# Eight samples' state updates, taken out of their own stage: outputs from turned states on TensorE, new states among MLP tiles

## The chip, the core and the metric

One core of a Trainium2 chip runs one inference step of a two-layer decoder trunk, for a prompt of 512 tokens and eight samples of one token each. The metric is device time in microseconds (us) of one launch; lower is better.

## What is computed

Layer 1 mixes time with RWKV-7: 16 heads of 64, each with a state S of 64 values by 64 keys. One token does this (cut from the reference):

```python
sa = einsum('nhij,nhj->nhi', S, -kk_t)
S = S * w_t[:, :, None, :] + sa[..., None] * (kk_t * a_t)[:, :, None, :] + v_t[..., None] * k_t[:, :, None, :]
out = einsum('nhij,nhj->nhi', S, r_t)
```

The prompt does it for 512 tokens, from a state of zeros; each of the eight samples does it for one token, from a state that is an input, and its new state is an output (`wkv_sample`). Then follow a group norm, a gate, an output projection, a squared-ReLU MLP (1024 to 4096 to 1024) and a gated embedding. All numbers are f32; the large products split each operand into a head and a rest and multiply three times.

## The kernel before

Activations lie with features on partitions and 520 columns of tokens: 512 of the prompt, then 8 of the samples (`T` = 520, `SEQ` = 512, `KC` = 8 blocks of 128 features, `HD` = `CH` = 64, `NS` = `NCH` = 8). Two heads share a block of 128 partitions, so most small products come as pairs on `half_rows`, 64 partitions each.

The work runs in blocks. All engines meet at a block's end, and within it they run their own lists and wait for each other's semaphores. Layer 1 is `mix_and_project`, `rates`, `chunks`, `sample_state`, `output`, and then `tail(1)`.

`chunks` (L2056) takes the prompt in 8 chunks of 64 tokens, software-pipelined: pass c of the loop solves chunk c's triangular system (six levels, a chain over POOL's masks, TensorE's products, ScalarE's and VectorE's copies) while `x_part`, `sa_part`, `o_part` and `s_part` apply chunk c-1 to the state. A ninth, last pass has only the latter for chunk 7, then `new_state` on VectorE, a turn (transpose by a product with an identity) of the prompt's state, its copy by ScalarE and its store by SP, whose landing SP waits for. SP loads the samples' states into `A` during the passes. POOL ends with eight diagonal matrices in `N_`.

`sample_state` (L2446) is a block of its own for the samples: POOL makes diagonals of the five vectors, TensorE spreads each over all partitions of a head with a product by `headones`, and VectorE goes through five rounds of eight samples: S times kk summed over keys, S times the decay, two outer products added, S times r summed. SP streams the next three weight units meanwhile and stores the eight new states.

`output` (L2522) norms, adds the bonus and gates. `tail` (L428) then is the output projection, the MLP in two halves of 16 tiles each (up, then down), and the embedding. Each tile of 128 features by 520 tokens takes 48 matmuls; four tile slots in PSUM rotate. VectorE takes an up tile out (`act`), ScalarE squares it and makes its head, VectorE the rest (`split_rest`). Weights come as units of 1 MB through a ring of four: SP loads, ScalarE makes the head (`weight_head`), POOL the rest (`weight_rests`), TensorE waits for it. Two split units fit, so a unit's head waits until the unit two before it is used up.

Of the kernel before, what the change touches and what calls it, by code (L numbers as in the profile page):

```python
# [139 lines left out]
def build(nc, a, o):  # L140

    with ExitStack() as top:
# [285 lines left out]
        def tail(layer, u0):  # L428

            HC = FF // 128 // 2  # L430
            with ExitStack() as ctx:
# [39 lines left out]
                c_1, c_2 = V_MLP + KC * layer, V_PLE + KC * layer  # L471
                bank = lambda t: (t + 3) // 2 % 2 * 4 + 2
# [3 lines left out]
                def _(sp):  # L476
# [10 lines left out]
                    if layer:  # L487
                        sp.wait_ge(windows_moved, 32 * NS)

# [21 lines left out]
                def _(act):  # L511
                    for k in range(KC):
# [37 lines left out]
                def _(dve):  # L550
# [13 lines left out]

                    for k in range(KC):
# [7 lines left out]
                    for b, (up, t, down, t_down) in enumerate(halves_):  # L573
                        for m in range(HC + 1):
# [1117 lines left out]
        def layer1():  # L1692
            with ExitStack() as c0:
                R = full
                with ExitStack() as c1:
# [10 lines left out]
                    dg_ready = sem("dg_ready")  # L1706
                    rows_landed = sem("rows_landed")
                    rk_ready = sem("rk_ready")
                    with ExitStack() as c2:
                        start = {"ident2": ident2, "dec_ready": dec_ready, "dg_ready": dg_ready,  # L1710
# [7 lines left out]
                        chunks(R, K, V, L, A, N_, twa, start)  # L1718
                    sample_state(R, K, V, L, A, N_, ident2, dec_ready, dg_ready, rows_landed)
# [336 lines left out]
        def chunks(R, K, V, L, A, N_, twa, start):  # L2056
# [5 lines left out]
            with ExitStack() as ctx:  # L2062
# [41 lines left out]

                with nc.Block(no_gpsimd_drain=True) as block:
                    @block.sync
                    def _(sp):
# [15 lines left out]
                    def _(pe):  # L2123
# [105 lines left out]

                        for q in range(4):  # L2230
# [586 lines left out]
```

## Time and profile before

| what | value |
|---|---|
| median of 3 runs | 2035.97 us (2033.48 to 2037.04) |
| profiled execution | 2042.51 us |
| its span, first to last instruction | 2040.7 us |
| mean granted TensorE clock | 0.959 of full |
| busy: TensorE, VectorE, ScalarE, POOL | 93%, 40%, 32%, 34% |
| the samples' own stage | 1443.4 to 1499.75 us |

The profile is one execution. PE is TensorE's matmuls, PEld its weight loads, DVE VectorE, ACT ScalarE, POOL GpSimd, SP the queue that issues transfers. An f32 matmul shows as two records. PEclk is the granted clock as a share of 2.4 GHz. A line number is a line of the kernel. The windows view gives for a stretch its length, then the busy time and the number of instructions of PE, PEld, DVE, ACT and POOL, the granted clock, and the transfers' share and GB/s. In the timeline a row is start, length, engine, line, operation, operands and their shapes, count, and in brackets the idle time before it and what ended that.

### The profile page before, as it was taken

Reading aid. Unit: us, or ns where it says so; the run is one execution under the profiler, and the core shown is the slowest. Engines: PE = TensorE matmul, PEld = TensorE weight load, DVE = VectorE, ACT = ScalarE, POOL = GpSimd, SP = SyncE. Lnnn points to the kernel's source line nnn. Section 1 sums busy time; section 2 is a strip of 40 time slices with the busy share of each in tenths; the row PEclk is TensorE's granted clock in tenths of the full one; section 3 lists DMA queues with packets and bytes.
Section 4 is the critical chain, followed back from the end, with each engine's and each line's share of the span. In section 5 each row is a group of like instructions: output and inputs, shape, how many; then the busy total and the mean of one; then the engine's idle time right before and its main releaser. Section 6 shows DMA issues by size and latency. Waiting matters only on the chain. (4 is left out here: it accounts for less than half of the span.)

```text
span 2040.7 us, 50296 instructions
## 1 busy us (share of the span) xinstructions
PE 1897.2 (93%) x22779; PEld 1751.8 (86%) x22779; DVE 813.5 (40%) x1156; ACT 649.6 (32%) x1031; POOL 702.3 (34%) x310
## 2 busy tenths in 40 slices
PE   6998796999999999999799989999878999999998
PEld 5996574668999999999699969999438999999998
DVE  2004346773441033243622075564666531033243
ACT  3231343665432133222235232222023341133231
POOL 2320001663344434332124243333712334343432
PEclk8998897999999999999899979999989999999999
DMA  7303972143244222322212000000121232222211
GB/s 213 99 4 108 350 248 64 56 134 145 83 182 180 90 98 84 104 83 68 71 63 83 9 17 9 15 15 9 68 53 62 88 110 90 97 83 100 88 63 43
DMA packets 70897, 184.94 MB, mean 91 GB/s; under 512 B 33772, under 2 KB 45064, under 8 KB 56732
## 3 DMA queue, kind: packets, MB, share of 16 engines
q1 hardware_dynamic: 70684, 181.73, 26.7%
q8 instruction: 179, 2.93, 0.6%
q14 instruction: 34, 0.28, 0.0%
HBM read 173.85 MB, written 16.25 MB: 93 GB/s over the span
## 5 line engine op out<-in xcount | busy, mean ns | idle before, releaser
L328 POOL TENSOR_TENSOR ws_t<-ring,ws_t 128x2048 fp32r<-128x2048 f32 x80 | 368.2, 4603 | 622.2 <-ACT ws_t L301 622.2
L257 PE MATMUL P<-hidh,ws_t 128*128 128x260 f32 x2688 | 436.9, 284 | 6.9 <-DVE hidl L341 6.9
L257 PE MATMUL P<-uh,ws_t 128*128 128x260 f32 x2560 | 416.7, 284 | 6.2 <-DVE ul L397 6.2
L257 PEld LDWEIGHTS P<-hidh,ws_t 128*128 128x128 f32 x2688 | 372.5, 190 | 7.3 <-issue 7.3
L257 PEld LDWEIGHTS P<-uh,ws_t 128*128 128x128 f32 x2560 | 353.9, 189 | 7.2 <-DVE ul L397 6.8
L257 PE MATMUL P<-hidl,ws_t 128*128 128x260 f32 x1344 | 272.0, 284 | 0.0
L257 PE MATMUL P<-ul,ws_t 128*128 128x260 f32 x1280 | 258.3, 283 | 0.0
L301 ACT ACTIVATE ws_t<-ring 128x2048 fp32r<-128x2048 f32 x80 | 152.8, 1910 | 286.4 <-PE P L257 286.4
L257 PEld LDWEIGHTS P<-hidl,ws_t 128*128 128x128 f32 x1344 | 208.5, 190 | 0.0
L257 PEld LDWEIGHTS P<-ul,ws_t 128*128 128x128 f32 x1280 | 197.6, 189 | 0.0
L556 DVE TENSOR_TENSOR h<-h,P 128x520 f32<-128x520 f32 x48 | 33.4, 696 | 338.5 <-PE P L257 338.5
L1572 POOL TENSOR_SCALAR S_<-S_,st_ 128x512 f32<-128x512 f32 (+3 forms) x72 | 81.3, 1145 | 192.1 <-DVE st_ L1617 192.1
L579 DVE SCALAR_TENSOR_TENSOR act<-P,rstd 128x520 f32<-128x520 f32 x64 | 44.7, 699 | 213.5 <-PE P L257 212.1
L257 PE MATMUL P<-xmh,ws_mix 128*128 128x260 f32 x768 | 127.8, 287 | 2.0 <-ACT tg L1847 2.0
L257 PE MATMUL P<-xh_in,ws_in 128*128 128x260 f32 x640 | 105.1, 286 | 8.0 <-DVE xl_in L341 8.0
L257 PEld LDWEIGHTS P<-xmh,ws_mix 128*128 128x128 f32 x768 | 107.7, 190 | 3.1 <-issue 2.6
L528 ACT ACTIVATE sqr<-act 128x520 f32<-128x520 f32 x64 | 40.8, 638 | 217.8 <-DVE act L579 217.8
L2333 POOL TENSOR_TENSOR ring<-G,twa 128x512 f32<-128x512 f32 x48 | 68.4, 1425 | 116.5 <-DVE ring L2407 90.6
L328 POOL TENSOR_TENSOR ws_mix<-ring,ws_mix 128x2048 fp32r<-128x2048 f32 x12 | 55.9, 4661 | 147.9 <-ACT ws_mix L301 147.9
L341 DVE TENSOR_TENSOR hidl<-sqr,hidh 128x520 fp32r<-128x520 f32 x64 | 101.3, 1584 | 4.1 <-ACT hidh L337 4.1
L257 PEld LDWEIGHTS P<-xh_in,ws_in 128*128 128x128 f32 x640 | 89.5, 192 | 8.7 <-issue 8.1
L257 PE MATMUL P<-xml,ws_mix 128*128 128x260 f32 x384 | 77.7, 284 | 0.0
(360 smaller groups left out, 2890.1 us busy)
## 6 DMA issues: line engine op xcount, KB each, us to landing
ring<-in_weights SPq DMA_DIRECT2D x104, 1024.0 KB, 4.9
ring<-in_rows SPq DMA_DIRECT2D x32, 384.0 KB, 4.4
raw<-in_rows SPq DMA_DIRECT2D x32, 384.0 KB, 4.9
ring<-in_cv_slc SPq DMA_DIRECT2D x64, 128.0 KB, 2.2
full<-in_win_k SPq DMA_DIRECT2D x8, 512.0 KB, 4.0
ring<-in_win_v SPq DMA_DIRECT2D x8, 512.0 KB, 4.4
out_win_k<-in_win_k SPq DMA_DIRECT2D x8, 512.0 KB, 5.8
out_win_v<-in_win_v SPq DMA_DIRECT2D x8, 512.0 KB, 6.5
```

The costliest lines, as they stand in the source:

```text
L257: mm = pe.matmul(P[:, n // 2 % 2 * 4 + 2 * m + hf, 0:HT], w, xs[:, i * nk + k, hf * HT:(hf + 1) * HT], start=first_k and w is wh and xs is xh,
L301: act.activation(ws[:, u % 2, 0, :], ring[:, u % RING, :], ACT.Copy).then_inc(whead_ready, 1)
L328: pool.tensor_tensor(ws[:, u % 2, 1, :], ring[:, u % RING, :], ws[:, u % 2, 0, :].bitcast(F32), ALU.subtract).then_inc(wsplit_ready, 1)
L341: dve.tensor_tensor(dst, src, xh.bitcast(F32), ALU.subtract).then_inc(xsplit_ready, 1)
L528: act.activation(sqr[:, m % 2, :], act_[:, m % 2, :], ACT.Square).then_inc(hid_squared, 1)
L556: dve.tensor_tensor(hv, hv, tile(t + m), ALU.add).then_inc(tile_free, 1)
L579: dve.scalar_tensor_tensor(out=halves(act_[:, m % 2, :]), in0=tile(t + m), scalar=0.0, in1=halves(rstd[:, :]), op0=ALU.max, op1=ALU.mult)\
L1572: mm = pool.tensor_scalar(x, x, st[:, w % SB, 4 + j:5 + j], None, ALU.mult)
L2333: pool.tensor_tensor(XL[:, e % 2, :, :], G[:, c % 2, 0, :, 0, :], level[:, lv, :].unsqueeze(1).to_broadcast([128, KC, CH]), ALU.mult).then ...
```

## The change

The block `sample_state` goes. Its outputs and its states are made in two places.

The outputs are made in the last pass of `chunks`. TensorE turns the eight states, VectorE and ScalarE copy the turned states into `N_`, and 128 small products of a turned state by two columns give S times -kk and S times (decay x r) at once. What is missing in S_new times r are the two outer products, which shrink to numbers per head: (kk x a)·r and k·r, made by one product with `headones`. POOL packs the samples' columns at the end of chunk 2's pass (`pack_samples`, nine instructions of 64 elements), VectorE puts the five parts together (`sample_outputs`). TensorE also turns the three vectors decay, kk x a and k into rows (`turn_rows`), which SP stores to DRAM.

The new states are made in `tail(1)`, in the MLP: ScalarE loads a state again, and the three rows broadcast over 64 partitions each, into free parts of `full`; VectorE makes five steps to a state, one to a tile in the up products and four after every second tile in the down products of the first half; ScalarE stores the state. The wait for the stores and the streaming of three weight units move to SP's list in `output`.

```diff
@@ tail @@
+                    state_row = lambda s: full[:, 2 + s % 2, 0:KC * HD]
+                    line_row = lambda x: full[:, 4 + x % 4, 0:KC * HD]
+                    last_use = lambda x: STEPS * (x // 3) + (1, 3, 5)[x % 3]
...
@@ tail, scalar @@
+                    def load_state(s):
+                        if s >= 2:
+                            act.wait_ge(state_out, 16 * (s - 1))
+                        act.dma_start(state_row(s), a["state_wkv"][:, s, :, :].rearrange("p n j -> p (n j)"))\
+                           .then_inc(state_in[s % 2], 16)
+                    def load_line(x):
+                        if x >= 4:
+                            act.wait_ge(state_step, last_use(x - 4))
+                        line = sample["rows"][x % 3].rearrange("p (s n) j -> p s (n j)", n=KC)
+                        for p in range(2):
+                            act.dma_start(line_row(x)[64 * p:64 * p + 64, :],
+                                          line[p, x // 3, :].unsqueeze(0).to_broadcast([64, KC * HD]))\
+                               .then_inc(line_in[x % 4], 16)
+                    def store_state(s):
+                        act.wait_ge(state_step, STEPS * (s + 1))
+                        act.dma_start(o["wkv_s"][:, s, :, :].rearrange("p n j -> p (n j)"), state_row(s))\
+                           .then_inc(state_out, 16)
+                    def sample_moves(steps):
...
+                        if steps == 0:
+                            act.wait_ge(sample["rows_out"], 16 * 6)
+                            for s in range(2):
+                                load_state(s)
+                            for x in range(4):
+                                load_line(x)
+                            return
+                        if steps % STEPS == 0:
+                            store_state(steps // STEPS - 1)
+                        if steps % STEPS == 1 and 2 <= steps // STEPS + 1 < NS:
+                            load_state(steps // STEPS + 1)
+                        for x in range(4, 3 * NS):
+                            if last_use(x - 4) == steps:
+                                load_line(x)
...
+                        if b:
+                            for i in range(4):
+                                sample_moves(HC + 2 * KC - 4 + i)
                         for m in range(HC):
                             act.wait_ge(tile_free, t + m + 1)
+                            if b == 0:
+                                sample_moves(m)
+                            elif m <= 8:
+                                sample_moves(2 * HC + m)
...
+                        if b and sample:
+                            act.wait_ge(state_out, 16 * NS)
                         for m in range(0, KC, 2):
+                            if b == 0 and m:
+                                for i in range(4):
+                                    sample_moves(HC + 2 * m - 4 + i)
@@ tail, vector @@
+                    def sample_step(i):
...
+                        s, at = i // STEPS, i % STEPS
+                        if i:
+                            dve.wait_ge(state_step, i)
+                        if at == 0:
+                            dve.wait_ge(state_in[s % 2], 16 * (s // 2 + 1))
+                        if at in (0, 1, 3):
+                            x = line_no(s, (at + 1) // 2)
+                            dve.wait_ge(line_in[x % 4], 32 * (x // 4 + 1))
+                        if at in (1, 3):
+                            mm = dve.tensor_tensor(heads(line_row(x)), heads(line_row(x)), by(at // 2), ALU.mult)
+                        else:
+                            x = line_no(s, at // 2)
+                            mm = dve.tensor_tensor(state_row(s), state_row(s), line_row(x), ALU.add if at else ALU.mult)
+                        mm.then_inc(state_step, 1)
...
+                            if b == 0 and m < HC:
+                                sample_step(m)
+                            elif b and m < 8:
+                                sample_step(2 * HC + m)
...
                                 add_product_tile(t_down, m)
+                                if m % 2:
+                                    for i in range(4):
+                                        sample_step(HC + 2 * m - 2 + i)
@@ chunks, sync @@
+                        sp.wait_ge(rows_copied, 1)
+                        for v in range(3):
+                            for p in range(2):
+                                at = v * 128 + p * HD
+                                sp.dma_start(sample["rows"][v, p], rows_out[:, at:at + HD]).then_inc(sample["rows_out"], 16)
+                        sp.wait_ge(sample["rows_out"], 16 * 6)
                         sp.wait_ge(x_ready, NCH + 1)
                         sp.dma_start(o["wkv_p"], X[:, :, :]).then_inc(stores, 16)
-                        sp.wait_ge(stores, state["stores"])
@@ chunks, tensor @@
+                        def turn_state(s):
+                            if s == 0:
+                                pe.wait_ge(start["rows_landed"], 16 * NS)
+                            if s >= 4:
+                                pe.wait_ge(odd_ready if s % 2 else even_ready, (s - 4) // 2 + 1)
+                            for n in range(KC):
+                                for p, r in half_rows:
+                                    mm = pe.matmul(P[r, TURN_BANK[s % 4], n * HD:(n + 1) * HD],
+                                                   A[r, n, s * HD:(s + 1) * HD], ident2[r, :], start=True, stop=True)
+                            mm.then_inc(state_turned, 1)
+                        def turn_rows():
+                            pe.wait_ge(pack_ready, 1)
+                            for v in range(3):
+                                pe.matmul(P[0:NS * KC, 0, v * 128:(v + 1) * 128], row_pack(v), ident[:, :],
+                                          start=True, stop=True)
+                            pe.matmul(P[:, 0, 384:512], headones[:, :], scalar_pack, start=True, stop=True)\
+                              .then_inc(rows_turned, 1)
+                        def state_products():
+                            pe.wait_ge(even_ready, NS // 2)
+                            pe.wait_ge(odd_ready, NS // 2)
+                            for s in range(NS):
+                                for n in range(KC):
+                                    x = KC * s + n
+                                    for p, r in half_rows:
+                                        mm = pe.matmul(P[r, 1, 2 * x:2 * x + 2], N_[r, n, s * HD:(s + 1) * HD],
+                                                       key_query[r, x, :], start=True, stop=True)
+                            mm.then_inc(sample_done, 1)
...
                                 if before and lv == 0:
                                     x_part(c - 1)
+                                if c == NCH and lv == 0:
+                                    for s in range(4):
+                                        turn_state(s)
...
+                                if c == NCH and lv == 1:
+                                    turn_rows()
+                                    turn_state(4)
+                                    turn_state(5)
...
+                        turn_state(6)
+                        turn_state(7)
+                        state_products()
                         pe.wait_ge(s_ready, NCH + 1)
@@ chunks, scalar, gpsimd, vector @@
+                        def odd_state(s):
+                            act.wait_ge(til_ready, NCH)
+                            act.wait_ge(state_turned, s + 1)
+                            act.activation(turned_state(s), by_n(TURN_BANK[s % 4]), ACT.Copy).then_inc(odd_ready, 1)
...
                                     (xc, sac, oc)[lv](c - 1)
+                                if c == NCH and lv < 3:
+                                    for s in ((1, 3), (5,), (7,))[lv]:
+                                        odd_state(s)
+                        def pack_samples():
+                            pool.wait_ge(start["dec_ready"], 1)
...
-                        for c in range(NCH):
-                            pool.tensor_tensor(N_[:, :, c * CH:(c + 1) * CH],
...
+                        def even_state(s):
+                            dve.wait_ge(state_turned, s + 1)
+                            dve.tensor_copy(turned_state(s), P[:, TURN_BANK[s % 4], :].rearrange("p (n j) -> p n j", n=KC))\
+                               .then_inc(even_ready, 1)
+                        def copy_rows():
+                            dve.wait_ge(rows_turned, 1)
+                            dve.tensor_copy(rows_out, P[0:NS * KC, 0, 0:3 * 128]).then_inc(rows_copied, 1)
+                        def sample_outputs():
...
+                            dve.wait_ge(pack_ready, 1)
+                            step(dve.tensor_tensor(part_b, values, P[:, 0, 448:512], ALU.mult))
+                            dve.wait_ge(sample_done, 1)
+                            dve.tensor_tensor(part_b, part_b, y[:, :, 1], ALU.add)
+                            step(dve.tensor_copy(by_key, y[:, :, 0]))
+                            step(dve.tensor_tensor(part_a, by_key, P[:, 0, 384:448], ALU.mult))
+                            step(dve.tensor_tensor(samples_of(L), by_rows(part_a), by_rows(part_b), ALU.add))
...
+                                if c == NCH and lv < 3:
+                                    for s in ((0, 2), (4,), (6,))[lv]:
+                                        even_state(s)
+                                        if s == 2:
+                                            copy_rows()
                                 if before and lv == 3:
                                     new_state(c - 1)
...
+                        sample_outputs()
-        def sample_state(R, K, V, L, A, N_, ident2, dec_ready, dg_ready, rows_landed):
...
@@ output, sync @@
                         sp.dma_start(pick[:, :], a["pick"]).then_inc(stage_in, 16)
+                        sp.wait_ge(stores, state["stores"])
+                        stream_weights(sp, U_WO + RING)
```

## Rows read from the trace of the kernel before

**Rows 1.** Windows view: busy time of each engine by stage, granted clock, transfers.

```profile
1427.90:1440.90 13.00, 9.25 (x295) 8.72 (x291) 1.67 (x3) 2.39 (x4) 7.02 (x7) 0.99 0.01 3
...
1443.40:1499.75 56.35, 39.92 (x80) 14.70 (x80) 50.67 (x73) 0.00 (x0) 38.45 (x32) 0.89 0.31 93
...
1580.00:2040.70 460.70, 448.43 (x3710) 447.29 (x3708) 144.49 (x139) 132.41 (x138) 173.63 (x38) 0.99 0.25 84
```

**Rows 2.** Timeline of the last pass: start, length, engine, line, operation, times.

```profile
1430.02 0.60 ACT L2293 ACTIVATE rstd<-P 128x512 f32<-128x512 f32 x1 [2.65 <-PE P L2189]
...
1432.65 0.33 PE L2208 MATMUL P<-AR,S 64*64 64x64 f32 x4 [0.75 <-ACT SA L2297]
...
1437.25 0.28 PE L2224 MATMUL P<-ring 64*64 64x64 f32 x4
...
1439.05 1.01 PEld L2264 LDWEIGHTS P<-ident,S 64*64 64x64 f32 x32 [1.65 <-DVE S L2420]
...
1440.24 0.60 ACT L2293 ACTIVATE rstd<-P 128x512 f32<-128x512 f32 x1 [3.93 <-PE P L2264]
```

**Rows 3.** Timeline at the border between the samples' stage and `output`.

```profile
1498.96 0.23 DVE L2520 COPY L<-sa 128x64 f32<-128x64 f32 x1
1499.75 0.35 SPq L2562 DMA_DIRECT2D g<-in_rwkv_g  x1
```

**Rows 4.** Timeline of TensorE's weight loads in layer 0's one-column products.

```profile
183.01 2.99 PEld L870 LDWEIGHTS P<-pe_,cw 64*64 64x64 f32 x195 [0.22 <-issue]
187.03 0.96 PEld L870 LDWEIGHTS P<-pe_,cw 64*64 64x64 f32 x59 [1.03 <-issue]
```

**Rows 5.** Windows view of four stretches with a low clock or a pause of TensorE.

```profile
188.00:191.30 3.30, 2.54 (x96) 2.35 (x92) 3.16 (x5) 0.00 (x0) 0.00 (x0) 0.50 0.39 92
...
1499.70:1505.70 6.00, 5.56 (x13) 3.93 (x14) 0.29 (x1) 3.68 (x6) 2.23 (x3) 0.51 0.30 101
...
1971.00:1976.00 5.00, 2.07 (x16) 1.70 (x14) 5.00 (x3) 2.16 (x4) 3.46 (x1) 1.00 0.00 0
1976.00:1980.00 4.00, 3.70 (x15) 3.27 (x15) 2.54 (x5) 0.00 (x0) 0.00 (x0) 0.58 0.00 0
```

**Rows 6.** Timeline of SP's queue around the stage: issues of transfers.

```profile
1440.93 0.36 SPq L2116 DMA_DIRECT2D out_wkv_p<-rstd  x1
1443.44 1.30 SPq L221 DMA_DIRECT2D ring<-in_weights  x3
1487.37 7.39 SPq L2467 DMA_DIRECT2D out_wkv_s<-A  x8
```

**Rows 7.** Transfers view: size and median us from issue to landing.

```profile
out_wkv_p<-rstd SPq DMA_DIRECT2D x1, 256.0 KB, 2.0
```

**Rows 8.** Timeline of the last MLP's tiles: VectorE, ScalarE's heads, POOL's rests.

```profile
1609.42 0.70 DVE L579 SCALAR_TENSOR_TENSOR act<-P,rstd 128x520 f32<-128x520 f32 x1 [0.70 <-ACT rstd L425]
...
1621.84 0.70 DVE L579 SCALAR_TENSOR_TENSOR act<-P,rstd 128x520 f32<-128x520 f32 x1 [2.13 <-PE P L257]
1622.46 0.69 DVE L341 TENSOR_TENSOR hidl<-sqr,hidh 128x520 fp32r<-128x520 f32 x1
...
1628.22 2.71 DVE L341 TENSOR_TENSOR hidl<-sqr,hidh 128x520 fp32r<-128x520 f32 x1
...
1612.57 1.90 ACT L301 ACTIVATE ws_t<-ring 128x2048 fp32r<-128x2048 f32 x1
...
1725.70 1.92 ACT L301 ACTIVATE ws_t<-ring 128x2048 fp32r<-128x2048 f32 x1 [9.62 <-PE P L257]
...
1614.55 4.60 POOL L328 TENSOR_TENSOR ws_t<-ring,ws_t 128x2048 fp32r<-128x2048 f32 x1 [8.14 <-ACT ws_t L301]
```

**Rows 9.** Timeline at the start of chunk 3, and POOL's one 64-element row.

```profile
1289.87 1.27 POOL L2333 TENSOR_TENSOR ring<-G,twa 128x512 f32<-128x512 f32 x1
...
1293.15 1.07 PE L2157 MATMUL P<-ident,ring 64*64 64x32 f32 x32
...
1500.10 0.32 POOL L2568 TENSOR_TENSOR full<-full,K 128x64 f32<-128x64 f32 x1
```

More of the change, by code:

```diff
@@ L425, in late_root, with tail @@
             act.activation(rstd[:, :], rstd[:, :], ACT.Sqrt).then_inc(rstd_ready, 1)
-        def tail(layer, u0):
+        def tail(layer, u0, sample=None):
             HC = FF // 128 // 2
@@ L471, in tail @@
                 c_1, c_2 = V_MLP + KC * layer, V_PLE + KC * layer
+                if sample:
+                    STEPS = 5
+                    state_row = lambda s: full[:, 2 + s % 2, 0:KC * HD]
+                    line_row = lambda x: full[:, 4 + x % 4, 0:KC * HD]
+                    line_no = lambda s, v: 3 * s + v
+                    last_use = lambda x: STEPS * (x // 3) + (1, 3, 5)[x % 3]
+                    state_in = [sem(f"state_in{i}") for i in range(2)]
+                    line_in = [sem(f"line_in{i}") for i in range(4)]
+                    state_step = sem("state_step")
+                    state_out = sem("state_out")
                 bank = lambda t: (t + 3) // 2 % 2 * 4 + 2
@@ L488, in _ @@
                         sp.wait_ge(windows_moved, 32 * NS)
+                    if sample:
+                        sp.wait_ge(state_out, 16 * NS)
                 @block.gpsimd
@@ L563, in add_and_prepare @@
                         late_dve(dve, at, KC - 1, x0, col, *u)
+                    def sample_step(i):
+                        if not sample:
+                            return
+                        s, at = i // STEPS, i % STEPS
+                        by = lambda f: sample["factors"][:, f, KC * s:KC * (s + 1)].unsqueeze(2).to_broadcast([128, KC, HD])
+                        heads = lambda x: x.rearrange("p (n j) -> p n j", n=KC)
+                        if i:
[11 more added lines that the diff above has]
+                        mm.then_inc(state_step, 1)
                     for k in range(KC):
@@ L1709, in layer1 @@
                     with ExitStack() as c2:
-                        start = {"ident2": ident2, "dec_ready": dec_ready, "dg_ready": dg_ready,
+                        start = {"ident2": ident2, "dec_ready": dec_ready,
                                  "rows_landed": rows_landed, "rk_ready": rk_ready,
@@ L1717, in layer1 @@
                         rates(R, K, L, A, N_, twa, wa2, inv, kk_root, start)
-                        chunks(R, K, V, L, A, N_, twa, start)
-                    sample_state(R, K, V, L, A, N_, ident2, dec_ready, dg_ready, rows_landed)
+                        chunks(R, K, V, L, A, N_, twa, start, sample)
                     output(R, K, V, L, tg, rk_ready)
@@ L2054, in decays, with chunks @@
                .then_inc(start["ls_ready"], 1)
-        def chunks(R, K, V, L, A, N_, twa, start):
+        def chunks(R, K, V, L, A, N_, twa, start, sample):
             with ExitStack() as ctx:
@@ L2103, in chunks @@
                 tu_no = lambda c, lv, hf: 2 * (c * (LEV + 1) + lv) + hf + 1
+                by_rows = lambda x: x.rearrange("p (s n) -> p s n", n=KC)
+                samples_of = lambda x: x[:, :, SEQ:T].rearrange("p n s -> p s n")
+                row_pack = lambda v: K[:, v, 0:NS * KC]
+                key_query = K[:, 3, 0:2 * NS * KC].rearrange("p (x two) -> p x two", two=2)
+                scalar_pack = K[:, 4, 0:2 * NS * KC]
+                rows_out = K[0:NS * KC, 5, 0:3 * 128]
+                part_a, part_b = K[:, 6, 0:NS * KC], K[:, 7, 0:NS * KC]
+                turned_state = lambda s: N_[:, :, s * CH:(s + 1) * CH]
+                TURN_BANK = (2, 3, 6, 7)
+                pack_ready = sem("w_pack_ready")
+                state_turned = sem("w_state_turned")
+                even_ready = sem("w_even_ready")
+                odd_ready = sem("w_odd_ready")
+                rows_turned = sem("w_rows_turned")
+                rows_copied = sem("w_rows_copied")
+                sample_done = sem("w_sample_done")
                 with nc.Block(no_gpsimd_drain=True) as block:
@@ L2322, in _ @@
                     def _(pool):
+                        def pack_samples():
+                            pool.wait_ge(start["dec_ready"], 1)
+                            for v, x in enumerate((L, A, K)):
+                                pool.tensor_copy(by_rows(row_pack(v)), samples_of(x))
+                            half = lambda i: by_rows(key_query[:, :, i])
+                            pool.tensor_scalar(half(0), samples_of(N_), -1.0, None, ALU.mult)
+                            pool.tensor_tensor(half(1), samples_of(L), samples_of(R), ALU.mult)
+                            for i, x in enumerate((A, K)):
+                                at = slice(i * NS * KC, (i + 1) * NS * KC)
+                                pool.tensor_tensor(by_rows(scalar_pack[:, at]), samples_of(x), samples_of(R), ALU.mult)
+                            pool.tensor_copy(by_rows(sample["factors"][:, 1, :]), samples_of(V)).then_inc(pack_ready, 1)
                         pool.wait_ge(stage_in, landed)
@@ L2699, in build @@
         tail(0, U_OUT)
-        layer1()
-        tail(1, U_WO)
+        with ExitStack() as both:
+            sample = {"factors": sb(both, "factors", [128, 2, NS * KC]), "rows_out": sem("sample_rows_out"),
+                      "rows": nc.dram_tensor("sample_rows", [3, 2, NS * KC, HD], F32, kind="Internal").ap()}
+            layer1(sample)
+            tail(1, U_WO, sample)
         with nc.Block(no_gpsimd_drain=True) as block:
```

79 lines of the change are left out of this document (7 added, 72 removed).

## Prediction, made before the changed kernel was run

> **What bounds the kernel now.** I read the page first, for the span and the busy shares, then the windows view stage by stage, because TensorE's 93% is an average over stages with different limits. [rows 1] show three of them. In the last pass of the chunk loop (13.0 us) TensorE is busy 9.25 us. In the samples' own stage (56.35 us) VectorE is busy 50.67 us in 73 instructions and TensorE only 39.92: VectorE sets that stage's length. In the second MLP (460.7 us of the last `tail`) TensorE is busy 448.43 us and every other engine under 174: there only a late tile or a late weight costs anything. Next I read the timeline around the stages' borders: the last pass's order on TensorE, with the copies between [rows 2], and the samples' stage's last instruction and the next stage's first [rows 3]. The samples' stage is serial between two others, so what leaves it leaves the time, and what comes into the last pass comes on top.
>
> **What is removed.** The stage from its beginning at 1443.4 to 1499.75, and before it the wait for the `wkv_p` store to land (the copy ends at 1440.84, the store is issued at 1440.93 [rows 2, 6]): 40 matmuls (80 records), 32 diagonal products of POOL, 73 VectorE instructions, eight stores of SP (7.39 us of its queue [rows 6]). POOL's eight diagonals in the last pass go too; they end ahead of TensorE's pass and free nothing on the path.
>
> **What the last pass becomes.** The unit is a record of TensorE, two to an f32 matmul. The 160 records of `o_part` and `s_part` start between 1432.65 and 1437.25, 156 of them in 4.60 us: 29.5 ns each [rows 2]. A turned state is 16 matmuls, 32 records, 0.94 us (the old 32-record turn shows 1.01 us with its end [rows 2]); eight are 7.55 us.
> - `x_part` starts with the stretch at 1427.9 [rows 1] and gives TensorE free at 1429.8 (64 records). Turns 0 to 3: 1433.6. The wait of `sa_part` for ScalarE's copy, which ends at 1430.62 [rows 2], is filled by them.
> - `sa_part` 0.94: 1434.5. `turn_rows`, 8 wider records at four times the unit: 0.94, 1435.4. Turns 4 and 5: 1437.3. They wait for copies of states 0 and 1, made by VectorE and ScalarE (0.6 to 0.7 us each) from about 1431: no wait.
> - `o_part` and `s_part`, 4.72: 1442.0. ScalarE's copy of `sa_part`'s result ended some 1.5 us before they start. Turns 6 and 7: 1443.9.
> - `state_products` waits for the copy of state 7: about 1.0 us (the old turn's loads end at 1440.06 and its copy at 1440.84 [rows 2], and TensorE has to start). Queued behind it are the turn of the prompt's state, its copy and so the end of the stage. Start 1444.9. `new_state` (0.69 twice) is behind `even_state(6)` on VectorE, ends near 1445.3, and hides under the products.
> - The products are 128 matmuls of a 64x64 weight by two columns, 256 records. The nearest row is layer 0's one-column stream with the same weights and the same number of records: 195 loads in 2.99 us, then a gap of 1.03 us with nothing to wait for, then the rest [rows 4]: 5.0 us from 183.0 to 188.0. Bounds: 256 at the pace of the first 195 are 3.9 us; at the 29.5 ns of the 64-column records 7.5; at half the clock 10 to 15. I take 5.0, since that row has weight, count and nearly the width: 1449.9.
> - Turn and copy of the prompt's state: 1.8 us as now (1439.05 to 1440.84 [rows 2]). The one-column stream, though TensorE was busy in it, is followed by 3.3 us at a granted clock of 0.50, the 1.2 GHz level [rows 5]; I add 0.5 us: 1452.2. `sample_outputs` on VectorE (four small instructions after `sample_done`, at the 0.23 us of the old last copy [rows 3], 1.0 us with their waits) ends at 1451.1, under that.
> - SP issues the `wkv_p` store (0.09 + 0.36 [rows 6]) and no longer waits for it; then the border between stages, 0.56 (1499.19 to 1499.75 [rows 3]): `output` starts near 1453.1 instead of 1499.75. **46.6 us gained**, bounds 36 (products at 15) and 48.
>
> SP's queue: its wait for `rows_copied` comes near 1436, six small stores follow at 0.4 us and land by 1441; `wkv_p` behind them is not asked for until 1452. In `output` SP waits for the store's landing (2.0 us [rows 7]) before it streams three weight units; ScalarE wants the first of them some 48 us later, so that costs nothing. `output` itself I leave as it is: it starts after a TensorE pause now, with 6 us at 0.51 [rows 5], and will again. With a full clock its first 12 records could give up to 2 us; a later recovery could cost 1.5.
>
> **POOL's packing in chunk 2**: nine instructions of 64 elements, the one row of that size 0.32 us [rows 9], so 2.3 to 3 us, in front of chunk 3's first masked product. That ended at 1291.1, TensorE wanted it at 1293.15 [rows 9]: 2.0 us of cover. Cost 0.5, bounds 0 and 1.6.
>
> **The second MLP.** 40 VectorE steps of 128x512 at 0.69 us. A weight's head comes every 11.5 us (9.62 idle and 1.92 busy [rows 8]), for two tiles of 5.77. The step after an odd tile runs before POOL starts; after an even tile VectorE's split already waits for POOL (2.71 us from 1628.22, where it takes 0.69 alone [rows 8]) and the step follows it, ending near 1631.7 where the next tile comes at 1633.4. So the steps fit, and TensorE, four tile slots deep, would not feel 5 us of lateness. In the down products four steps follow each second tile, 11 us before the next weight is due. If that cover were gone, 40 steps would cost 28 us.
>
> ScalarE gets 64 DMA issues: 8 loads and 8 stores of states, 24 rows in two halves. Before shows none on ScalarE. SP's rows give 0.36 (256 KB in 2 KB rows), 0.43 (three in 1.30) and 0.92 (eight in 7.39, in 256-byte pieces) [rows 6]. The new ones are 2 KB rows: 0.40, bounds 0 and 0.92. Where they come two or three to an odd tile they delay the weight's head by 0.8 to 1.2 us; the head to POOL to TensorE chain has 2.5 us (POOL ends at 1619.15, tile 3 is done at 1621.84 and the next needs that weight [rows 8]). Covered. **The ten issues in front of the first tile are not.** Act 0 ends at 1610.1 [rows 8], and ScalarE is held from there to 1614.1. VectorE's step 0 waits behind act 0 for state 0 and row 0: fourth issue plus 2.0 us of landing [rows 7] and some queueing, 1614.1; queued behind it is act 1, which ends at 1615.5. ScalarE then issues two more (0.8), squares and copies (1.2), and takes the weight's head at 1617.5 instead of 1612.57 [rows 8]. POOL ends at 1624.1, 2.45 us after TensorE wanted it. A TensorE pause of some 2.9 us between 1971 and 1976 (busy 2.07 of 5) is followed by 4 us at a granted clock of 0.58 [rows 5], some 1.7 us lost; I charge that as well. **4.2 us lost**, bounds 0 and 9. The waits of ScalarE for `state_out` and `state_step` fall where a store is 5.8 us old or in the down products, where its next weight head is 11 us away. SP's last wait for `state_out` stands behind the whole weight stream, long after the last store.
>
> **Sum.** -46.6 + 0.5 + 4.2 = -41.9 us. The profiled execution took 2042.5 (span 2040.7), so it would give 2000.6. The median shown is 2035.97, 6.5 below it; the same difference gives **1994.0 us**.
>
> **Rivals.**
> - *ScalarE is hardly held by an issue.* Up to 0.2 us each the first head is late by less than 2.5 us and nothing stalls: 1989.8. For it: nothing in the trace shows ScalarE issuing. Against: SP's queue takes 0.36 us at the least.
> The Trainium skill, DMA: Bandwidth & Descriptors (Issuing engines are not separate DMA queues), says that the time in which a sequencer initiates a DMA is usually small relative to the DMA. By that rule the burst would cost next to nothing and the time would be this rival's; the trace's 0.36 beside 2.0 of landing is a fifth, which neither proves nor refutes it for ScalarE.
> - *The clock falls inside the products*, since so few columns move: 10 us instead of 5, the turn behind them 0.4 longer: 1999.4, and 2004 at the 64-column pitch. For it the 0.50 behind the one-column stream [rows 5]; against, that stream itself kept its pace to its end.
> - *The first burst is dearer*, 0.92 an issue: the first head 9.8 us late, 7.3 of stall and the clock: 1999.
> - *Slower than before*: an issue holds ScalarE so long that every pair of tiles waits for its weight. With n issues at an odd tile the pair loses n times the issue less 2.5 us (n is 2, 3, 3, 2, 3 in the first half and 2 in the second), the burst twelve times the issue less 2.4. At 2.35 us an issue these make the 46 us gained; beyond that it is slower. Nothing near it: 0.92 is the dearest row. At 3 us: some 2053 us.
> - *No change*: the next stage could be held by something that the old stage covered. The weights are the only candidate, and they have 48 us.
>
> **Chances.** Forecast 0.50 (own range 1990 to 1998), light issues 0.17, clock in the products 0.17, dear burst 0.12, slower 0.03, no change 0.01. The range 1986 to 2004 takes in the bounds of the first four cases. About 0.2% (4 us) is what a measurement of this kernel can tell from nothing: faster 0.96, same 0.01, slower 0.03.
>
> **What would show it.** The windows view should give some 25 us from 1427.9 to the start of `output`, with 256 records in about 5 us and a lower clock behind them. One TensorE wait of 2 to 3 us for POOL near the fifth tile of the first up products and none after; VectorE steps of 0.69 us, some stretched behind POOL. I am wrong if TensorE waits for weights in later tiles too, if steps wait for their loads, or if `output` or the chunks before the last change length.

## The result, and the profile after

The changed kernel takes 2007.11 us (median of four runs, 2004.52 to 2009.40) and the kernel before 2035.70 (four runs, 2033.48 to 2037.04): a ratio of 0.986, 95% interval 0.9843 to 0.9877. It is faster, as forecast, by 28.6 us and not by 41.9; 2007.1 lies above the range's end of 2004. Ratios further down are against the kernel before on the same chip, where its median was 2036.4 to 2038.1 us; times from different chips compare no better than that.

I cut both profiled executions at four instructions that both have: POOL's copy at the end of chunk 2, `x_part` of the last pass, the table load at the start of `output`, and ScalarE's first weight head of the `tail`. Of the kernel before, two of these are not among the rows shown so far (timeline view):

```profile
1288.28 0.40 POOL L2340 COPY ring<-ring 128x256 f32<-128x256 f32 x1 [3.27 <-DVE ring L2407]
...
1547.95 0.63 ACT L312 ACTIVATE ws_t<-ring 128x512 fp32r<-128x512 f32 x1 [23.46 <-PEq L2559]
```

The same instructions of the changed kernel, with the packing that now stands behind the copy (timeline):

```profile
1283.18 0.40 POOL L2509 COPY ring<-ring 128x256 f32<-128x256 f32 x1 [3.26 <-DVE ring L2573]
1283.52 0.30 POOL L2483 COPY K<-L 128x64 f32<-128x64 f32 x1
...
1285.76 0.29 POOL L2490 COPY factors<-V 128x64 f32<-128x64 f32 x1
...
1424.03 0.31 PE L2296 MATMUL P<-S,AR 64*64 64x64 f32 x4
...
1457.44 1.28 ACT L2749 ACT_TABLE_LOAD   x1 [0.92 <-PEq L2209]
...
1505.61 0.63 ACT L312 ACTIVATE ws_t<-ring 128x512 fp32r<-128x512 f32 x1 [23.45 <-PEq L2676]
```

| stretch | before, us | after, us | forecast | measured |
|---|---|---|---|---|
| chunk 2's end to `x_part` of the last pass | 139.6 | 140.8 | +0.5 | +1.2 |
| `x_part` to `output` | 71.8 | 33.4 | -46.6 | -38.4 |
| `output` | 48.2 | 48.2 | 0 | 0 |
| `tail(1)` to the span's end | 492.8 | 500.1 | +4.2 | +7.3 |
| sum | | | -41.9 | -29.9 |

The sum agrees with the 28.6 of the medians. The spans differ by 35.0 because the profiled execution of before reached chunk 2's end 5.1 us later, in work that is the same in both; in the twelve profiles of this study with the change in them that copy starts between 1279.6 and 1285.3. Those 5.1 us answer to most of the 6.5 us that I had subtracted to go from 2000.6 to 1994.0.

**The last pass.** Timeline of its end, which answers to [rows 2, 3]:

```profile
1440.63 0.60 ACT L2455 ACTIVATE N_<-P 128x512 f32<-128x512 f32 x1 [3.20 <-PE P L2346]
1441.37 12.71 PE L2365 MATMUL P<-K,N_ 64*64 64x2 f32 x256 [0.85 <-ACT N_ L2455]
1453.88 2.01 PE L2413 MATMUL P<-ident,S 64*64 64x64 f32 x32
1454.18 0.22 DVE L2605 TENSOR_TENSOR K<-K,P 128x64 f32<-128x64 f32 x1 [12.40 <-PE P L2365]
...
1455.92 0.60 ACT L2442 ACTIVATE rstd<-P 128x512 f32<-128x512 f32 x1 [14.70 <-PE P L2413]
1456.61 0.36 SPq L2226 DMA_DIRECT2D out_wkv_p<-rstd  x1
```

The products start 17.3 us after `x_part`, where I had 17.0. Then 256 records take 12.71 us instead of 5.0. The windows view (columns as in [rows 1]) shows TensorE busy throughout while the granted clock, third from the right, goes to 0.50, the 1.2 GHz level, and the number of records falls with it:

```profile
1442.00:1443.00 1.00, 1.00 (x38) 1.00 (x35) 0.00 (x0) 0.00 (x0) 0.00 (x0) 0.88 0.00 0
1443.00:1444.00 1.00, 1.00 (x23) 1.00 (x24) 0.00 (x0) 0.00 (x0) 0.00 (x0) 0.50 0.06 16
1444.00:1448.00 4.00, 4.00 (x79) 4.00 (x79) 0.00 (x0) 0.00 (x0) 0.00 (x0) 0.50 0.00 0
```

A count in this view takes in every record that touches the window, also those that began before it, so a window of 1 us shows some 5 to 7 too many here. By their starts in the trace the products begin 35 in their first microsecond, one every 29 ns, and 19 in a microsecond once the clock is at 0.50, one every 53. I took such counts for starts in the expectations below: what they call 38 and 41 in a microsecond is 34 or 35, and layer 0's 70 to 82 is 68, one every 15 ns.

**The tail.** Timeline around the first tiles of the second MLP, which answers to [rows 8]; ACTq are the issues of ScalarE:

```profile
1567.08 0.70 DVE L661 SCALAR_TENSOR_TENSOR act<-P,rstd 128x520 f32<-128x520 f32 x1 [0.70 <-ACT rstd L425]
1567.81 1.99 ACTq L527 DMA_DIRECT2D full<-in_state_wkv  x2
1569.84 5.03 ACTq L535 DMA_DIRECT2D full<-sample_rows  x8
1573.81 0.69 DVE L644 TENSOR_TENSOR full<-full 128x512 f32<-128x512 f32 x1 [6.03 <-DMA full<-sample_rows]
1574.91 0.64 ACT L585 ACTIVATE sqr<-act 128x520 f32<-128x520 f32 x1 [7.87 <-issue]
1575.64 1.10 ACTq L535 DMA_DIRECT2D full<-sample_rows  x2
1578.00 1.90 ACT L301 ACTIVATE ws_t<-ring 128x2048 fp32r<-128x2048 f32 x1
1579.99 4.52 POOL L328 TENSOR_TENSOR ws_t<-ring,ws_t 128x2048 fp32r<-128x2048 f32 x1 [15.93 <-ACT ws_t L301]
1584.60 0.77 PE L257 MATMUL P<-uh,ws_t 128*128 128x260 f32 x2 [5.14 <-issue]
```

Ten issues hold ScalarE for 7.1 us, the weight's head comes 10.9 us after act 0 instead of 3.15, POOL's rest ends at 1584.5, and TensorE has waited 5.14 us for it. The trace puts the wait down to "issue"; POOL's end 0.1 us earlier names it. The clock is then 0.66 over ten microseconds (windows):

```profile
1580.00:1590.00 10.00, 5.40 (x26) 5.43 (x27) 9.07 (x3) 4.14 (x5) 9.13 (x2) 0.66 0.36 133
```

The rest of the tail has TensorE's waits of before and no other.

### The profile page after: what moved, and what is told of

Its sections match the earlier page's. It is cut to its first block and busy times, and to the rows that moved or that the text cites. A ratio compares the mean times of both kernels' runs of the same rounds, so it can differ in the third digit from the quotient of the medians.

```text
span 2005.7 us, 51135 instructions
## 1 busy us (share of the span) xinstructions
PE 1878.7 (94%) x23219; PEld 1756.2 (88%) x23219; DVE 819.8 (41%) x1133; ACT 651.9 (33%) x1035; POOL 661.2 (33%) x278
## 5 line engine op out<-in xcount | busy, mean ns | idle before, releaser
L618 DVE TENSOR_TENSOR h<-h,P 128x520 f32<-128x520 f32 x48 | 33.4, 696 | 314.0 <-PE P L257 314.0
L341 DVE TENSOR_TENSOR hidl<-sqr,hidh 128x520 fp32r<-128x520 f32 x64 | 106.4, 1663 | 6.8 <-ACT hidh L337 6.8
```

The costliest lines, as they stand in the source:

```text
L341: dve.tensor_tensor(dst, src, xh.bitcast(F32), ALU.subtract).then_inc(xsplit_ready, 1)
L618: dve.tensor_tensor(hv, hv, tile(t + m), ALU.add).then_inc(tile_free, 1)
```

## Experiments

**The products' width, one run.** What holds them: the clock, or a product with a new weight by itself?

```diff
-mm = pe.matmul(P[r, 1, 2 * x:2 * x + 2], N_[...], key_query[r, x, :], ...)
+mm = pe.matmul(P[r, 1, x % 2 * 64:x % 2 * 64 + 64], N_[...], K[r, 3, 0:64], ...)
```

> The 128 products read 64 columns instead of 2 (the samples' outputs of layer 1 are then not what the reference computes). In the changed kernel the 256 records took 12.71 us and the granted clock fell to 0.50 some 1.5 us into them; before the fall 38 records started in a microsecond. Theory A, so few columns let the clock fall: with 64 columns it stays at 1.00, a record takes the 30 ns of the turns (64 records in 2.03 us), the products take 7.6 us and the turn behind them 1.15 instead of 2.01. Rival 1, a product with a fresh 64x64 weight takes 50 ns whatever the clock: 12.7 us or more. Rival 2, the pause of 0.85 us ahead of them brings the fall, not the columns: clock 0.50 again, and at the 62 ns of the turn at that clock (32 records in 2.01 us) some 15 us.

With 32 times the columns the products are 5 us shorter, behind the same pause, and the clock stays at 1.00 (timeline, then windows):

```profile
1443.36 7.68 PE L2365 MATMUL P<-K,N_ 64*64 64x64 f32 x256 [0.85 <-ACT N_ L2455]
1450.85 1.13 PE L2413 MATMUL P<-ident,S 64*64 64x64 f32 x32
```

```profile
1444.00:1446.00 2.00, 2.00 (x76) 2.00 (x73) 0.00 (x0) 0.00 (x0) 0.00 (x0) 1.00 0.03 8
1446.00:1448.00 2.00, 2.00 (x76) 2.00 (x74) 0.00 (x0) 0.00 (x0) 0.00 (x0) 1.00 0.00 0
```

Theory A's numbers (7.6 and 1.15); both rivals fall. From the first product to the turn it is 7.49 us by 256, 29 ns a record: the pace that the two-column products had before their clock fell. One run: 2002.66 us.

**The products among wide work, timed.** Groups behind each block of `o_part` and `s_part`, turns 6 and 7 ahead of `s_part`.

```diff
+with_o = lambda n: state_products(4 * n, 4 * n + 4)
+with_s = lambda n: state_products(4 * KC + 2 * n, 4 * KC + 2 * n + 2)
-o_part(c - 1, 0)
+o_part(c - 1, 0, with_o if c == NCH else None)
...
-turn_state(6)
-turn_state(7)
-state_products()
+state_products(6 * KC, NS * KC)
```

> The same products, put in groups among the products of 64 columns: states 0 to 3 behind the eight parts of o_part, 4 and 5 behind those of s_part, 6 and 7 after it; turns 6 and 7 come before s_part, so that nothing waits for their copies. Theory A: the clock stays at 1.00, a product's record takes some 27 ns (38 in a microsecond), the stretch from x_part to output falls from 33.4 to some 25.5 us (6 of clock in the products, 0.9 in the turn behind, 0.9 of waiting), the time from 2007.1 to some 1999.5. Rival 1, a product costs 50 ns by itself: under 1 us gained, 2006.5 or so. Rival 3, groups of 8 to 16 such records among wide ones still let the clock fall: half of the gain or less, 2003 or more.

Timeline:

```profile
1420.51 0.31 PE L2296 MATMUL P<-S,AR 64*64 64x64 f32 x4
...
1430.65 0.58 PE L2368 MATMUL P<-K,N_ 64*64 64x2 f32 x16
1431.47 0.58 PE L2368 MATMUL P<-K,N_ 64*64 64x2 f32 x16
...
1442.20 2.21 PE L2368 MATMUL P<-K,N_ 64*64 64x2 f32 x72
1444.28 1.13 PE L2421 MATMUL P<-ident,S 64*64 64x64 f32 x32
...
1446.97 1.28 ACT L2757 ACT_TABLE_LOAD   x1 [0.92 <-PEq L2209]
```

The clock is 1.00 to the end of the last group. `x_part` to `output` takes 26.5 us instead of 33.4, and the time is 2000.76 us (five runs, 1996.49 to 2004.19), ratio 0.9825 (0.9812 to 0.9839): theory A again, some 1 us short of its 25.5 and 1999.5. The last 72 records take 2.08 us up to the turn, 29 ns each, where I had 27.

**Why the row that I sized them by ran so fast.** Layer 0's stream [rows 4] had the clock, the weights and the count, and still started 68 records in a microsecond where the products start 35. Two differences stand out: one column, and an order over the array in which every second pair of products writes to the other half of the partitions. Each was given to the products alone.

```diff
+mm = pe.matmul(P[r, 1, 2 * x:2 * x + 1], N_[...], key_query[r, x, 0:1], ...)
```

> The products read one column instead of two (the samples' outputs then miss a part). The question is why the row I sized them by, layer 0's one-column stream, starts 70 to 82 records in a microsecond and the products at the same clock only 41. D1, the width: one column gives 65 or more in a microsecond here too, the 256 records take 4 to 5 us. D2, the order on the array: the old stream goes in turn to four pairs of partition halves for weights and result, the products to two; then one column changes nothing, 41 in a microsecond as long as the clock holds, 10 to 13 us in all.

```diff
+q = p if n % 2 == 0 else 1 - p
+mm = pe.matmul(P[64 * q:64 * q + 64, 1 + n % 2, 2 * x:2 * x + 2], N_[...], key_query[r, x, :], ...)
```

> Two columns as before, but every second block of 128 partitions writes its result to the other half of the partitions, in the next bank, as layer 0's stream does (the samples' outputs then miss a part). D2: 65 or more records in a microsecond, 256 in 4 to 5 us, my 5.0. D1: 41 in a microsecond until the clock falls, 10 to 13 us.

Timelines, of the one column and of the crossed order:

```profile
1443.50 12.95 PE L2365 MATMUL P<-K,N_ 64*64 64x1 f32 x256 [0.85 <-ACT N_ L2455]
```

```profile
1438.43 2.98 PE L2366 MATMUL P<-K,N_ 64*64 64x2 f32 x192 [0.85 <-ACT N_ L2457]
1442.70 1.75 PE L2366 MATMUL P<-K,N_ 64*64 64x2 f32 x64 [1.29 <-issue]
```

D2: half the columns save nothing; the order gives some 15 ns a record (192 in 2.98 us), half of the 29, and behind 192 records the same unexplained gap as behind the old stream's 195. Even here the clock is down by the last 64 (1.75 us). One run each: 2009.32 and 1997.36 us.

**The steps two tiles later, the burst where it was (one run).** Does ScalarE's burst make the head late, or VectorE's step 0, which waits 6.03 us for its rows with act 1 behind it?

```diff
-if b == 0 and m < HC:
-    sample_step(m)
+if b == 0 and LATER <= m < HC:
+    sample_step(m - LATER)
```

> The steps of VectorE start two tiles later; ScalarE's ten issues stay ahead of the first tile's square. Theory B, the issues hold ScalarE: its first square still starts some 7.8 us after the first tile is taken out, the first weight head comes at most 1 us earlier than in the changed kernel (10.9 us after act 0), and TensorE's wait for POOL near the fifth tile is still 4 us or more (5.14 there, 2.45 would be what I had predicted). Rival, VectorE's step 0 waiting 6.03 us for the rows to land holds act 1 and so the head: without that wait the head comes 5 us earlier and TensorE waits under 1 us.

Timeline:

```profile
1565.98 0.70 DVE L664 SCALAR_TENSOR_TENSOR act<-P,rstd 128x520 f32<-128x520 f32 x1 [0.70 <-ACT rstd L425]
1566.86 0.70 DVE L664 SCALAR_TENSOR_TENSOR act<-P,rstd 128x520 f32<-128x520 f32 x1 [0.18 <-PE P L257]
1573.48 0.64 ACT L588 ACTIVATE sqr<-act 128x520 f32<-128x520 f32 x1 [7.53 <-issue]
1575.89 1.91 ACT L301 ACTIVATE ws_t<-ring 128x2048 fp32r<-128x2048 f32 x1
...
1582.50 0.77 PE L257 MATMUL P<-uh,ws_t 128*128 128x260 f32 x2 [4.14 <-issue]
```

Act 1 is done early, and the head still comes 9.9 us after act 0 and TensorE waits 4.14: the issues hold it, and VectorE's wait hides behind them. One run: 2004.30 us.

**The first issues earlier, timed.**

```diff
-state_row = lambda s: full[:, 2 + s % 2, 0:KC * HD]
+state_row = lambda s: full[:, 3 - s % 2, 0:KC * HD]
...
-if steps == 0: (states 0 and 1, rows 0 to 3)
+# behind the second weight's head of the output projection
+for x in range(1, 4):
+    load_line(x)
+# ahead of late_root
+act.wait_ge(summed, KC * (at1 + 1))
+load_state(0); load_line(0)
+act.wait_ge(ssum_ready, i1 + 1)
+load_state(1)
```

> The first ten issues move: the rows 1 to 3 to the beginning of the output projection, states 0 and 1 and row 0 to the time in which VectorE makes the norm's reciprocal (ScalarE waits 7.0 us there). Nothing else changes. Theory B: the tail, 500.1 us in the changed kernel and 492.75 before, goes back to 493 to 494, with no TensorE wait of several us near the fifth tile; time 2000 to 2001. Rival, the 7.3 us come from the 40 steps and their later transfers (VectorE behind POOL, ScalarE's two or three issues at odd tiles): the wait at the fifth tile goes, others appear or stay, the tail is 497 or more; time 2004 or more.

Timeline of ScalarE:

```profile
1513.06 4.11 ACTq L535 DMA_DIRECT2D full<-sample_rows  x6
1517.21 0.64 ACT L391 ACTIVATE full<-h 128x520 f32<-128x520 f32 x1 [4.01 <-issue]
...
1558.88 0.40 ACTq L527 DMA_DIRECT2D full<-in_state_wkv  x1
1559.30 1.12 ACTq L535 DMA_DIRECT2D full<-sample_rows  x2
1562.10 0.34 ACTq L527 DMA_DIRECT2D full<-in_state_wkv  x1
1566.27 0.64 ACT L425 ACTIVATE rstd<-rstd 128x520 f32<-128x520 f32 x1 [7.02 <-DVE rstd L421]
1567.67 0.64 ACT L590 ACTIVATE sqr<-act 128x520 f32<-128x520 f32 x1 [0.77 <-DVE act L666]
```

The same ten issues take 6.0 us and cost nothing. The wait at the fifth tile is gone, none takes its place, and the tail is 491.6 us: all of the loss came from the first burst, and the 40 steps and 54 later issues are hidden. The time is 1995.91 us (1994.24 to 2002.36), ratio 0.9804 (0.9788 to 0.9819), 11.2 less than the changed kernel where I expected 6 to 7. Of that the tail is 8.5, and in this profile the products happened to keep the clock longer (10.39 us instead of 12.71).

**Fewer, larger issues (one run).** What sets the price of an issue?

```diff
-for p in range(2):
-    act.dma_start(line_row(x)[64 * p:64 * p + 64, :], line[p, x // 3, :].unsqueeze(0).to_broadcast([64, KC * HD]))
+act.dma_start(line_row(x), line[:, x // 3, :].unsqueeze(1).to_broadcast([2, 64, KC * HD]))
```

> Each row is fetched by one transfer for all 128 partitions instead of two for 64 each, so the burst ahead of the first square has 6 issues instead of 10. Theory B1, a broadcast row's issue costs by its destination partitions (0.63 us for 64 in the burst, 0.55 later): one for 128 takes 1.1 to 1.3, ScalarE is held as long (7.1 us) and TensorE waits some 5 us for the late weight. Rival B2, it costs by the issue: 0.6 each or the 0.33 to 0.36 of a state's load or store, the burst is 3.5 to 4.4 us, the first head comes 2.7 to 3.5 us earlier and TensorE's wait is 1.5 to 2.5 us, what the prediction had.

Neither came: the wait at the fifth tile is 11.7 us and the run 2012.46. Timeline and windows:

```profile
1566.57 9.32 ACTq L534 DMA_DIRECT2D full<-sample_rows  x4
...
1604.45 0.51 ACTq L534 DMA_DIRECT2D full<-sample_rows  x1
```

```profile
1570.00:1572.00 2.00, 2.00 (x19) 2.00 (x18) 0.00 (x0) 0.00 (x0) 0.00 (x0) 1.00 0.13 50
```

The same issue takes 0.51 us when nothing is in front of it (less than the two halves' 1.10) and 2.33 in the burst. The transfers' share is 0.13 there, the work of 2 of 16 engines (0.13 by 16), at 50 GB/s. The Trainium skill, DMA: Bandwidth & Descriptors (Why a DMA increments its semaphore by 16 and not by 1), says that a transfer runs on the largest number of engines, up to 16, that divides the slowest dimension of both its sides; the one I had made began with a dimension of 2, and the 0.13 agrees. A batch that drains slowly goes with an issuing engine that is held. That the slow draining is what holds it was not tried by itself.

**The packing behind chunk 7, timed.**

```diff
-if c == 2:
+if c == NCH - 1:
     pack_samples()
```

> POOL packs the samples' columns behind chunk 7 instead of chunk 2, where no next chunk waits for POOL. Theory C: in the changed kernel chunk 3 lost some 1.2 us against the kernel before (from POOL's first instruction of chunk 3 to the last pass 140.8 us instead of 139.6); this comes back, time some 2006, hardly to be told from 2007.1. Rival: turn_rows in the last pass now waits for the packing (2.5 us on POOL, due some 8 us after POOL's last chunk): no gain or up to 1 us lost.

Timeline:

```profile
1283.12 0.40 POOL L2509 COPY ring<-ring 128x256 f32<-128x256 f32 x1 [3.27 <-DVE ring L2573]
1283.48 1.27 POOL L2496 TENSOR_TENSOR full<-full,K 128x512 f32<-128x512 f32 x1
...
1423.81 0.29 POOL L2490 COPY factors<-V 128x64 f32<-128x64 f32 x1
...
1429.41 0.87 PE L2353 MATMUL P<-ident,K 128*64 128x128 f32 x6
```

From the copy to `x_part` (1422.76) it is 139.6 us again, and the packing ends 5 us before `turn_rows`. 2005.31 us (2003.39 to 2006.82), ratio 0.9842 (0.9826 to 0.9857): the profile shows the 1.2 us, the timing can't tell it from nothing.

**The three together.**

> All three edits: products among wide work, first transfers earlier, packing behind chunk 7. If the theories hold and the parts are independent, the gains add: 6.4 (2007.1 to 2000.8) and 11.2 (2007.1 to 1995.9), of which some 2.3 was the products keeping the clock longer in those runs, so 15 to 17.5 with 1 for the packing; 1989 to 1992. If they share the same gain, 1995.

1992.39 us (1991.04 to 1992.70), ratio 0.9776 (0.9762 to 0.9791): 14.7 less than the changed kernel, just above the 1989 to 1992 that I expected. `x_part` to `output` is 26.4 us, the tail 492.8.

**With the crossed order too**, and the three again on the same chip. A product with a swapped identity brings the odd blocks' results back.

```diff
+q = half_rows[p ^ n % 2][1]
+mm = pe.matmul(P[q, 1 + n % 2, 2 * x:2 * x + 2], N_[...], key_query[r, x, :], ...)
...
+pe.matmul(P[:, 3, 0:64], swap, odd_y, start=True, stop=True).then_inc(swapped, 1)
```

> The three edits together, and the products over four pairs of partition halves: every second block's result goes to the other half of the partitions and one more product with a swapped identity brings it back under the turn's copy. D2: among wide products a record takes some 16 ns (192 in 2.98 us in the crossed run) instead of 26, so the 256 take 4.1 instead of 6.9 us where the clock stays; 2 to 3 us less from the last pass to output (26.4 us with the three edits), 0.3 to 0.6 of it given back if sample_outputs now ends after the copy of the turn. Time 1989.5 to 1990.5. Rival: a wide neighbour on two halves sets the pace of a short group, 26 ns again, or the clock falls with fewer columns in a microsecond: no gain, 1992 or more.

> The three edits once more, for the comparison on one chip: 1992.4 and 26.4 us from the last pass to output, as before.

The crossed version takes 1988.95 us (1986.07 to 1991.35), ratio 0.9759 (0.9746 to 0.9773), the fastest of all and a little under the 1989.5 to 1990.5 that I expected. The repetition of the three came out at 1996.68 (1993.18 to 2000.51), ratio 0.9805 (0.9789 to 0.982), 4.3 above the first time: in its profile the clock falls within the last 72 products, which take 3.09 us instead of 2.21, and the turn behind them 1.96. In the crossed version a group of 16 records takes 0.45 us (0.58 uncrossed), the clock holds, and `x_part` to `output` is 24.4 us: 2.1 less than the three together had in their first profile (26.45), 3.8 less than in the second (28.1). The medians lie 7.7 us apart, but the profiled execution of the crossed version is its slowest of five and that of the repetition its fastest. From chunk 2's end on these two differ by 6.4 us: the 3.8 here, 1.4 in `output` and 1.2 in the tail; up to there the crossed one was 4.5 us later, in work that is the same in both. Against the first time of the three the ratios' intervals overlap, so there the order's gain rests on the 2.1 us of the profiles.

## Why the prediction was wrong

- **What is removed, and the last pass up to the products: right.** The order, the fillings of waits and the wait for the last copy (0.85 us, where I had 1.0) came as worked out, within 0.3 us of 17.
- **The products: the step that failed.** "I take 5.0, since that row has weight, count and nearly the width" measured 12.71. Weight, count and width were the wrong marks of likeness: that row's pace comes from its order over the partition halves (the crossed run gives it back, one column doesn't), and in this order a record takes just what a 64-column one takes, 29 ns at the full clock. The low clock then nearly doubles it, to 53 (64 columns, or wide neighbours, take that away). I had this as a rival with 0.17, "10 us instead of 5", and 15 at the 64-column pitch; against it I held that layer 0's stream kept its pace to its end. That stream was over after 5 us; in the products the clock fell some 1.5 us in, or 2 to 4 us in other profiles; what sets the moment the runs don't show. Pace and clock were thus both wrong in this one step, by 7.7 us together: 2.5 for the pace (256 at 29 ns are 7.5 us, which stood among my bounds) and 5.2 for the clock. The Trainium skill, TensorEngine Tiling (Array Packing), has both halves of the pace: a matmul of one column lasts as long as one of 60 (Instruction Overhead), and the array in this mode is four independent tiles (The Solution). The runs agree (35 records in a microsecond with two columns, 34 with 64, 68 with all four pairs of halves in use).
- **Turn, copy and border behind them: right.** 3.4 us from the last product to `output`, where I had 3.2 with 0.5 for the low clock in it; the turn took 2.01, against 1.13 where the clock held.
- **SP and `output`: right.** Six stores cost SP 0.76 each rather than 0.4 and stayed hidden; nothing waits for `wkv_p`; `output` is as long as before and starts at 0.50 again.
- **POOL's packing: +1.2**, within 0 to 1.6 but not the 0.5 of the sum: it lasts 2.5 us, so 1.3 of it was covered and not 2.0.
- **The MLP's steps: right.** VectorE is busy 211 us of the tail instead of 160, so the steps cost it 51 and not 28, stretched behind POOL (up to 5.04 us for one), and TensorE feels none of it. The later issues are covered too.
- **The first burst: the right chain, a term mis-sized.** Issues at 0.40 were to hold ScalarE 4.0 us; they held it 7.1 (1.0 for a state, 0.63 for half a row). The wait for POOL was 5.14 instead of 2.45; the remaining 2.2 of the tail's 7.3, where I had 1.7, I put down to the clock after it. My 0.40 was SP's 0.36 for a plain 256 KB transfer; outside a batch a state's issue on ScalarE takes that too (0.33 to 0.40), half a broadcast row 0.55.
The Trainium skill, DMA: Bandwidth & Descriptors (Issuing engines are not separate DMA queues), has the time of an issue as usually small relative to the transfer. Here ten issues took 7.1 us beside a median 3.2 us of landing; placed where ScalarE waits anyway they cost nothing, placed ahead of the tile that a weight hangs on they cost the tail its 7.3 us.
- **The rivals as a set.** The clock in the products and the dearer burst are independent and both came; I had put each beside a forecast with everything else as planned. With what the profile shows in their places (8.2 more from `x_part` to `output`, 3.1 more in the tail, 0.7 more for the packing) my own sum gives 1994.0 + 8.2 + 3.1 + 0.7 = 2006.0; the range ended at 2004 because no case held two of them.

## What to carry to other kernels

Price an operation by a row that agrees in its order over the array and in its neighbours, not in size alone, and where a change leaves a run of thin products, look for wide ones that they can stand among. A transfer's issue is work of the engine that issues it: put a burst where that engine waits, and name what hangs on its next instruction. Two rivals with different causes can both come true; a range has to hold their sum.

## What the runs showed of the hardware

- TensorE fully busy with 64x64 by 2 products fell to half its clock after some 1.5 to 4 us (1 us with one column); the same products in groups among 64-column ones kept it, except in the last 72 of one profile.
- At the full clock products on two pairs of partition halves start 34 or 35 records in a microsecond, with 1, 2 or 64 columns; on four pairs 68, with 1 or 2 (192 in 2.98 us). Behind some 190 of the latter in a row TensorE paused 1.0 to 1.3 us with nothing to wait for.
- A row fetched for 128 partitions by one transfer with a broadcast inside moved at 50 GB/s with 0.13 of the transfer engines; two transfers for 64 partitions each moved at 160 to 204 GB/s in the same place, with the weights' traffic.
